# Input projection of a hybrid attention and recurrence layer: plain products against Strassen's scheme

## The edit

The 2,048 tokens are taken in two sets of 1,024. A group is 256 columns of one kind with one set: both are cut into quarters (half of the contraction by half of the rows or columns), and seven products of half the contraction take the place of eight. Their sums and differences come from GpSimd for the operands and from VectorE for the results. The seven token operands of set 0 are made before the first group; those of set 1 are made between groups of set 0, stored to memory (`h_operands`) and loaded in the last group of set 0. All results come out by features. Values (V, HI) are then turned to tokens by TensorE. For Q and K the squares are split into two parts and multiplied with a block-diagonal 128x128 matrix of ones, which leaves each head's sum in all of its 64 rows; root, reciprocal and scaling act on whole 128x512 tiles. The masks are made in later groups.

```diff
-    ORDER = (Q, K, HF, HQ, HG, HI, V)
+    LAYOUT = ((HF, 0), (V, 0), (Q, 0), (HF, 1), (Q, 1), (V, 1), (K, 0), (HI, 0), (K, 1), (HI, 1), (HQ, 0), (HQ, 1), (HG, 0), (HG, 1))
+    PER = len(LAYOUT)
+    GROUPS = 2 * PER
+    BANK_OF = (X, Y, Z, Y, V_BANK, X, V_BANK)
...
-                        nc.vector.reciprocal(qk_rrms[:, t, :], qk_rms[:, t, :]).then_inc(rrms_made, 1)
...
+            def take_root(g, tile):   # ScalarE
+                n, q = AUX[g, tile], count(normed, g, tile)
+                act.wait_ge(aux_done, n + 1)
+                nc.scalar.activation(aux[n % 2][:], aux[n % 2][:], ACT.Sqrt, bias=eps[:], scale=1.0 / DH).then_inc(rooted, 1)
...
+            def divide(g, tile):   # VectorE
+                n, q = AUX[g, tile], count(normed, g, tile)
+                dve.wait_ge(rooted, q + 1)
+                nc.vector.reciprocal(aux[n % 2][:], aux[n % 2][:]).then_inc(inverted, 1)
+                dve.wait_ge(inverted, q + 1)
+                nc.vector.tensor_tensor(res(g, tile), res(g, tile), aux[n % 2][:], ALU.mult).then_inc(divided, 1)
...
+            for g in range(GROUPS):   # VectorE
+                for pos in range(OPERANDS):
+                    if pos == 0:
+                        if g:
+                            make_c12(g - 1)
+                            if gated(g - 1):
+                                gate(g - 1, TILE12)
...
+                        if not opens_set(g):
+                            low(g, 2)
+                    if pos == 2:
+                        make_u2(g)
+                    if pos == 4:
+                        make_v2(g)
+                        make_c21(g)
+                    if opens_set(g):
+                        for i in LATE.get(pos, ()):
+                            if g == 0 or i > 3:
+                                low_b(set_of(g), i)
...
+                    if normed(g - 1):
+                        if pos < 3:
+                            square_low(g - 1, pos + 1)
+                        if 1 <= pos < 5:
+                            divide(g - 1, pos - 1)
+                        if 2 <= pos < 6:
+                            norm_low(g - 1, pos - 2)
+                    if not opens_set(g) and g + 1 < GROUPS and pos in (2, 4):
+                        low(g + 1, pos // 2 - 1)
+                    if pos == 5:
+                        make_c22(g)
...
+            def sum_squares(g, tile):   # TensorE
+                q, dst = count(normed, g, tile), aux[AUX[g, tile] % 2][:]
+                pe.wait_ge(sq_lo_made, q + 1)
+                open_aux(g, tile)
+                pe.matmul(dst, pair_ones[:], sq_hi[:, q % 2, :], start=True, stop=False)
+                pe.matmul(dst, pair_ones[:], side_lo[:, tile, :], start=False, stop=True).then_inc(aux_done, 1)
...
+            for t in range(PAIRS):   # TensorE
+                first_turn(t)
+            pe.wait_ge(first_upper, HALF_SLABS * PAIRS)
+            pe.wait_ge(first_lower, HALF_SLABS * PAIRS)
+            for g in range(GROUPS):
+                n, u = set_of(g), unit_of(g)
+                banks = (x_bank[g % 2], y_bank, z_bank, v_bank)
+                for pos in range(OPERANDS):
...
+                    elif pos == 6:
+                        pe.wait_ge(c22_made, g + 1)
+                    for s in range(HALF_SLABS):
+                        hi, lo = right(b_hi[pos], s), right(b_lo[:, pos, :], s)
+                        pe.matmul(dst, a_hi[:, pos, s, :], hi, start=opens and s == 0, stop=False, skip_group_check=True)
+                        pe.matmul(dst, a_hi[:, pos, s, :], lo, start=False, stop=False, skip_group_check=True)
+                        last = pe.matmul(dst, full_lo[g % 2][:, pos, s, :], hi, start=False, stop=s == HALF_SLABS - 1, skip_group_check=True)
+                    last.then_inc(prod_done, 1)
+                    if pos < 4 and turned_out(g - 1):
+                        turn_tokens(g - 1, pos)
+                    if pos < 4 and normed(g - 1):
+                        sum_squares(g - 1, pos)
```

More of the change, by code:

```diff
@@ L128, in _, with make_level_mask @@
                 part = slice(m * DH, (m + 1) * DH)
-                nc.vector.memset(pair_sel[part, m:m + 1], 1.0)
-def make_level_masks(nc, pool, masks, work, made):
+                nc.vector.memset(pair_ones[part, part].bitcast(F32), 1.0)
+def make_level_mask(nc, pool, masks, work, made, m):
     width = masks.shape[2]
     chunks = width // (P // 2)
[L137 to L161, removed]
@@ new lines, in make_level_mask @@
+    steps = 4 * m
+    if steps:
+        pool.wait_ge(made, steps)
+    if m == LOW_LEVELS:
+        nc.gpsimd.memset(work[:], 0.0).then_inc(made, 1)
+        pool.wait_ge(made, steps + 1)
+        view = work[:].rearrange("p (c n) -> p c n", n=P)
+        nc.gpsimd.affine_select(out=view, in_=view, compare_op=ALU.not_equal, fill=1.0, base=0, pattern=[[0, width // P], [-1, P]],
+                                channel_multiplier=1).then_inc(made, 1)
+        pool.wait_ge(made, steps + 2)
+        nc.gpsimd.tensor_copy(masks[:, LOW_LEVELS, :], work[:]).then_inc(made, 1)
+        return
@@ new lines, in make_level_mask @@
+    j = 1 << m
+    nc.gpsimd.memset(work[:], 1.0).then_inc(made, 1)
+    view = work[:].rearrange("p (a n j) -> p a n j", a=chunks, j=j)
+    for base, sign, end in ((0, 1, 0), (j - 1, -1, 1)):
+        pool.wait_ge(made, steps + end + 1)
+        nc.gpsimd.affine_select(out=view, in_=view, compare_op=ALU.is_ge, fill=0.0, base=base,
+                                pattern=[[0, chunks], [-sign * 2 * j, P // (2 * j)], [0, j]],
+                                channel_multiplier=sign).then_inc(made, 1)
@@ L164, in load_quadrants @@
+    pool.wait_ge(made, steps + 3)
+    nc.gpsimd.tensor_copy(masks[:, m, :], work[:]).then_inc(made, 1)
 def load_quadrants(sp, source, pair, dst, sem):
@@ L287, in load_features, with project, kind, set_of @@
     sp.dma_start(dst, scratch[:, b * TB:(b + 1) * TB].rearrange("(h p) n -> p h n", p=P)).then_inc(sem, 16)
-def project(nc, x, attn_g, w_in, q_g, k_g, ident, pair_sel, eps, out, masks, early, lambdas, subln_g, hgrn_g, w_out,
-            out_operands):
-    KH = KS // 2
+def project(nc, x, attn_g, w_in, q_g, k_g, ident, pair_ones, eps, out, h_operands, masks, early, lambdas, subln_g, hgrn_g, w_out, out_operands):
     Q, K, V, HQ, HF, HI, HG = range(7)
-    ORDER = (Q, K, HF, HQ, HG, HI, V)
[L296 to L308, removed]
+    LAYOUT = ((HF, 0), (V, 0), (Q, 0), (HF, 1), (Q, 1), (V, 1), (K, 0), (HI, 0), (K, 1), (HI, 1), (HQ, 0), (HQ, 1), (HG, 0), (HG, 1))
+    PER = len(LAYOUT)
+    GROUPS = 2 * PER
+    PAIRS = SEQ // P // 4
+    X, Y, Z, V_BANK = range(4)
+    BANK_OF = (X, Y, Z, Y, V_BANK, X, V_BANK)
+    TILE21, TILE11, TILE22, TILE12 = range(4)
+    PLACE = {TILE21: (1, 0), TILE11: (0, 0), TILE22: (1, 1), TILE12: (0, 1)}
+    STRETCH = 3
+    FIRST_PIECE, FIRST_MASK = PER, PER + 6
+    EARLY = {3: 0, 4: 1, 5: 2}
+    EARLY_LOW = {3: 0, 5: 1, 6: 2}
+    LATE = {0: (3,), 2: (4,), 3: (5,), 4: (6,)}
+    def kind(g):
+        return LAYOUT[g % PER][0]
+    def set_of(g):
+        return g // PER
+    def opens_set(g):
+        return g % PER == 0
+    def closes_set(g):
+        return g == PER - 1
+    def normed(g):
+        return 0 <= g < GROUPS and kind(g) in (Q, K)
+    def turned_out(g):
+        return 0 <= g < GROUPS and kind(g) in (V, HI)
+    def gated(g):
+        return 0 <= g < GROUPS and kind(g) in (HQ, HG)
+    def keeps(g):
+        return kind(g) not in (V, HI)
+    AUX = {}
+    for g in range(GROUPS):
+        if normed(g) or turned_out(g):
+            for tile in range(4):
+                AUX[g, tile] = len(AUX)
+    def count(test, end, tile=0, sides=4):
+        return sides * sum(1 for g in range(end) if test(g)) + tile
+    def r_stores(g):
+        return sum(1 for m in range(g % 2, g + 1, 2) if keeps(m))
+    def s_stores(g):
+        return sum(1 for m in range(g + 1) if not gated(m))
+    def squares_of(g):
+        if 0 < g < PER - 1 and (g - 1) % STRETCH == 0 and (g - 1) // STRETCH < PAIRS:
+            return (g - 1) // STRETCH
+        return None
+    def unit_of(g):
+        if 0 < g < PER - 1 and (g - 1) % STRETCH and (g - 1) // STRETCH < PAIRS:
+            return (g - 1) // STRETCH * 2 + (g - 1) % STRETCH - 1
+        return None
@@ L334, in project @@
-        turned = [a.bank(f"turned{b}") for b in range(2)]
-        qk_turned = [a.bank(f"qk_turned{b}") for b in range(2)]
-        first_banks = (prod, (*turned, *qk_turned))
+        with ExitStack() as raw:
+            r = Alloc(nc, raw, "proj")
+            b_raw = r.sb("b_raw", [P, OPERANDS, HALF_SLABS * TB])
+            full1 = r.sb("full_raw", [P, OPERANDS + 1, HALF_SLABS, P])
+            silu = r.sb("side", [P, 4, TB])
+        b_lo = a.sb("b_lo", [P, OPERANDS, HALF_SLABS * TB], F32R)
@@ new lines, in project @@
+        x_bank = [a.bank(f"x_bank{k}") for k in range(2)]
+        y_bank, z_bank, v_bank = a.bank("y_bank"), a.bank("z_bank"), a.bank("v_bank")
```

(202 more changed lines are left out.)

788 lines of the change are left out of this document (421 added, 367 removed).

## What the kernel has to compute

```python
h = rms_norm(x, attn_norm_g[l])
proj = jnp.einsum('bsd,de->bse', h, w_in[l])            # 1024 x 3584, seven kinds of 512 columns
qd, kd, vd, qr, fr, ir, gr = jnp.split(proj, SPLIT_POINTS, axis=-1)
qd = rms_norm(qd.reshape(B, S, 8, 64), q_norm_g[l]) * (64 ** -0.5)
kd = rms_norm(kd.reshape(B, S, 8, 64), k_norm_g[l])
...  # differential attention on qd, kd, vd
lf = jax.nn.log_sigmoid(fr); kr = -jnp.expm1(lf); qr = silu(qr)
...  # chunkwise gated recurrence on qr, kr, ir, lf; its result times silu(gr)
x = x + jnp.einsum('bse,ed->bsd', mix, w_out[l])
x = x + (silu(rms_norm(x, ffn_norm_g[l]) @ w_gate[l]) * (h2 @ w_up[l])) @ w_down[l]
```

## The kernel as it stood

| | before |
|---|---|
| time, median of 3 | 2686.16 us (2683.54 to 2689.57) |
| profiled execution, its own time | 2681.72 us |
| its span in the profile | 2680.0 us |
| granted TensorE clock, mean | 0.985 |
| TensorE matmul (PE) busy | 2564.3 us, 96% |
| VectorE (DVE) busy | 1577.8 us, 59% |
| ScalarE (ACT) busy | 1133.5 us, 42% |
| GpSimd (POOL) busy | 883.2 us, 33% |

### Its profile

The page is one execution under the profiler, slowest core; times in us unless marked ns, Lnnn a source line. Parts: engine busy times, 40 slices in busy tenths (PEclk is TensorE's granted clock), DMA queues, the critical chain, the costliest instruction groups (busy, mean ns, idle before and its releaser), DMA issues. The chain is left out here.

```text
span 2680.0 us, 39215 instructions
## 1 busy us (share of the span) xinstructions
PE 2564.3 (96%) x15720; PEld 2149.1 (80%) x15720; DVE 1577.8 (59%) x1943; ACT 1133.5 (42%) x1901; POOL 883.2 (33%) x597
## 2 busy tenths in 40 slices
PE   7999999999898989888999999999999999999999
PEld 6888888887787878786877888887888887888887
DVE  5434344342777787776566666667666666456653
ACT  4434334332567677675563222224232223322221
POOL 4001100000515051404446554554555452236300
PEclk9999999999899999998999999999999999999999
DMA  4755555484543434217784333335334335777763
GB/s 158 266 174 191 196 209 186 136 255 132 136 103 100 123 101 123 61 66 265 230 288 142 103 114 91 107 104 195 106 105 116 93 102 186 260 261 272 244 203 130
DMA packets 343909, 430.79 MB, mean 161 GB/s; under 512 B 19248, under 2 KB 212784, under 8 KB 341040
## 3 DMA queue, kind: packets, MB, share of 16 engines
q1 hardware_dynamic: 343728, 428.29, 50.8%
HBM read 301.87 MB, written 129.50 MB: 161 GB/s over the span
## 5 line engine op out<-in xcount | busy, mean ns | idle before, releaser
L629 DVE TENSOR_TENSOR proj_w_lo<-proj_w_raw,proj_w_hi 128x2048 fp32r<-128x2048 f32 x56 | 130.5, 2330 | 230.1 <-ACT proj_w_hi L529 230.1
L1916 ACT ACTIVATE feed_a_hi<-lend_shared 128x1024 fp32r<-128x1024 f32 (+1 forms) x78 | 93.7, 1202 | 282.2 <-PE feed_v_bank L2224 142.0
L1196 ACT ACTIVATE att_expo<-att_ring,att_neg_max 128x1024 f32<-128x1024 f32 (+4 forms) x192 | 165.1, 863 | 110.7 <-DVE att_neg_max L1317 74.6
L791 PE MATMUL proj_prod<-proj_w_hi,proj_h_lo 128*128 128x512 f32 x512 | 200.2, 391 | 0.0
L2222 PE MATMUL feed_y_bank<-feed_b_hi,feed_a_hi 128*128 128x512 f32 x416 | 165.6, 398 | 18.5 <-DVE feed_results L2075 9.9
L1916 ACT ACTIVATE feed_a_hi<-ahead_full 128x1024 fp32r<-128x1024 f32 (+1 forms) x78 | 93.4, 1202 | 187.5 <-PE feed_y_bank L2224 137.4
L2224 PE MATMUL feed_y_bank<-feed_b_hi,feed_a_lo 128*128 128x512 f32 x416 | 164.0, 394 | 0.0
L2039 DVE TENSOR_TENSOR feed_a_lo<-lend_shared,feed_a_hi 128x1024 fp32r<-128x1024 f32 (+1 forms) x78 | 145.9, 1871 | 30.0 <-ACT feed_a_hi L1916 30.0
L2222 PE MATMUL feed_v_bank<-feed_b_hi,feed_a_hi 128*128 128x512 f32 x416 | 162.8, 391 | 0.1
L2224 PE MATMUL feed_v_bank<-feed_b_hi,feed_a_lo 128*128 128x512 f32 x416 | 162.0, 389 | 0.0
L2223 PE MATMUL feed_v_bank<-feed_b_lo,feed_a_hi 128*128 128x512 f32 x416 | 161.8, 389 | 0.0
(11 more groups left out here) (336 smaller groups left out, 7381.5 us busy)
## 6 DMA issues: line engine op xcount, KB each, us to landing
proj_w_raw<-in_w_in_dram SPq DMA_DIRECT2D x56, 1024.0 KB, 6.5
lend_shared<-in_w_gate_dram SPq DMA_DIRECT2D x88, 256.0 KB, 4.0
ahead_full<-in_w_up_dram SPq DMA_DIRECT2D x88, 256.0 KB, 4.0
ff<-ahead_results SPq DMA_DIRECT2D x88, 256.0 KB, 2.6
ff<-ahead_ff_sum SPq DMA_DIRECT2D x66, 256.0 KB, 3.2
operands<-ahead_results SPq DMA_DIRECT2D x48, 256.0 KB, 3.1
lend_lent<-ff SPq DMA_DIRECT2D x28, 384.0 KB, 3.3
down_f_raw<-ff SPq DMA_DIRECT2D x28, 384.0 KB, 3.2
```

The costliest lines, as they stand in the source:

```text
L629: nc.vector.tensor_tensor(w_lo[n % 2][:], w_raw[n % 2][:], w_hi[n % 2][:].bitcast(F32), ALU.subtract).then_inc(w_lo_made, 1)
L791: last = pe.matmul(prod[t][:], lo[:, s, tile], wh[:, k, :], start=False, stop=stop)
L1196: nc.scalar.activation(expo[b][:, m, key:key + width], ring[:, bank * 512:bank * 512 + width], ACT.Exp, bias=neg_max[:, b, m:m + 1], accum ...
L1916: nc.scalar.activation(a_hi[:, first:end], full[g % 2][:, first:end], ACT.Copy).then_inc(a_hi_made, 1)
```

## On the chip

Change in run time: +5.5%.

The kernel became slower: 2835.17 us (median of four runs, 2831.9 to 2838.23) against 2687.86 us (four runs, one more than above), a ratio of 1.055 with a 95% interval of 1.0532 to 1.0569. The prediction had the direction, but 65 us of loss in place of 147, and the time lies above its range.

A forecast was written before the change was run, and what follows sets the result against it. TensorE was taken to bound the projection. Net TensorE saving -62, VectorE's work in eight groups +80, start +37, token halves and later mixing loads +10 gave +65, so 2751 us, 8 in 10 between 2705 and 2785.

The forecast's parts named there:

- 3.3 us for 128x512: Head normalisation on VectorE: estimated time of one widened reciprocal, 0.203 + 504 x 0.0061 us, from narrow rows.
- The rival: Wide reciprocal costs no more than another pass or hides under next products: -15 us, 2671 us; chance of faster 0.18.
- the term of 80 us for the heads: Groups after query or key groups: little overlap of VectorE and TensorE, about 10 us in each of 8, +80 us.
- VectorE's 29 us of work: Group after a query or key group: four reciprocals 13.1, seventeen passes 11.7, low parts 4.1 us.
- TensorE's 20.8: Same group on TensorE: 84 product and 8 ones matmuls, 20.8 us.
- The gain of 76 us: Projection on TensorE: 336 fewer product matmuls at 0.2265 us each, 76 us removed.
- The start: Before and in the first group: turning 1,024 tokens, 20 GpSimd passes (36 us), seven VectorE operand splits; +37 us.
- The change of token halves and the hand-over: Between token halves and into the mixing stage, whose loads come later: +10 us.
- 14.5 for the ones products: Projection on TensorE: 64 added matmuls with ones, 14.5 us.

## Afterwards

### Why the prediction was right in direction and too small

The kernel after takes 2835.2 us, 147 us more than before. The main cause is the normalisation of the heads, which now acts on whole 128x512 tiles on VectorE and holds the seven-product scheme up: with it left out altogether the kernel took 2699.2 us, 134 to 136 us less. The 32 wide reciprocals are over half of that: with a plain copy in their place it took 2755.3 us, 78 to 80 us less. How the other 55 us or so divide between VectorE's other wide passes, ScalarE's passes, the 64 ones products and the waits between them was not tried.

**The reciprocal.** The forecast worked 3.3 us for 128x512 out of reciprocals of 128x8 and 128x16. 3.36 us were measured, 6.3 ns for each further element ((3358 - 203) / 504), against 0.69 us for a pass that adds or scales the same tile. The rival, that a wide reciprocal costs no more than another pass or that its excess hides under the next products, is out: of the 85 us by which the copies were shorter, 78 to 80 showed in the time. The Trainium skill, "VectorE: DVE Perf Modes", section "First, the fixed hardware budget", says that the reciprocal runs as a hardware iterative divide with a repeat count of 8. The trace fits this: the reciprocal takes 4.9 times as long as an ordinary pass (3.36 against 0.69 us).

**The step that failed** is the term of 80 us for the heads: that each of the eight groups behind a query or key group (a group is seven products of twelve matmuls) lasts about as long as VectorE's 29 us of work in it, so about 10 us more than TensorE's 20.8. VectorE's work was sized well: in the group that runs from 569.8 to 608.9 us it was busy for 30.4 us. But the group took 39.0. The forecast itself said that the seventh product waits for a sum made after most of this work; the product then has to be added to it, and the 10 us are the difference of 8.2 and less than 2 for the product. Here the sum ended at 603.9 us, 33.9 after the start of VectorE's first pass, and the product took 4.9 us more: 2.7 at full pace, and the rest because the granted clock was 0.54 behind an idle of 5.97 us, half of 2.4 GHz for most of the product. VectorE's waits were left out too: it idles 3.3 us before the sum, the longest time 1.95 us for ScalarE's split of the squares. TensorE's other wait in these groups, 39.8 us in all for one of the two auxiliary banks, falls inside VectorE's 33.9 us and so is not added. In the other seven groups the seventh product starts 33.0 to 34.7 us after the first (40.7 in one) and takes 4.3 to 5.3. The eight groups took 317.0 us, 39.6 each, so 18.8 over the 20.8 that TensorE needs: 150 us in place of 80 (of which some 8 in one group are the held queue of loads, below). Without the heads' part they took 168.1 us, and three later groups (4, 10 and 18 of the 28, counted from 0) were 15 us longer, so that not all of this showed in the time.

One run shows that the order counts, and not only the amount of work. With the sum placed ahead of the last quarter's reciprocal and scaling, and the same work, the kernel took 2798.3 us, 33 to 37 us less; TensorE's wait before the seventh product fell from 64.3 to 22.7 us, and some of it came back as waits in the following groups. Another run shows that the clock is a small part: with extra matmuls in the waits of four of the eight groups, which held the clock in three of the four seventh products, the kernel took 2829.1 us, with an interval that overlaps the one of the kernel after; in the trace those four groups were 5 us shorter together. The Trainium skill, "TensorE: Matmul & The Clock Gate", section "HAM oscillation — how this bites in real kernels", tells of a kernel in which TensorE waits for data before each tile and falls back to the low clock every time. The trace agrees for the wait before the seventh product (granted clock 0.54 behind it), but here most of the price is the wait itself.

**The gain of 76 us** from 336 fewer products was not wrong: products follow each other every 0.227 us as before. It was spent within the scheme. The start was forecast at +37 and cost 35: the first product begins at 50.5 instead of 20.9 us, and the first group takes 24.8 instead of 19.0. That the size came out is partly luck: GpSimd's 20 passes took 28 us in place of 36, and 6 us of idle time between them made up for most of it. The change of token halves and the hand-over were forecast at +10 and cost 21: the groups on both sides take 26.6 and 28.5 us, 17 over two plain ones, and the next stage begins 6.4 us after the last product's start instead of 2.1.

**A cost that was not foreseen** is the queue of loads in the first half of the tokens: the load of the next raw tokens waits in it for its buffer and keeps the weights of a later group behind it. Without the heads' part and with that load placed behind the weights the kernel took 2677.9 us, 17 us less by the ratios than without the heads' part alone (26.8 us in the three groups concerned), level with the kernel before (ratio 0.9987, 0.997 to 1.0004). With the heads' part in place this was not tried.

Together: -76 + 35 + 21 + 17 + 135 = +132 of 147, the 135 being the part of the heads, forecast with 94.5 (80 and 14.5 for the ones products), and the 17 being taken from the kernel without it. The other 15 us are not assigned to one cause. In the run without the heads' part, groups 17 and 18 still hold 9 us above two plain ones (22.0 + 25.1 - 2 x 19.0), and why was not tried. That the seven products gain nothing clear of noise without the heads' part is thus shown; whether they could with a shorter start was not tried.

### What to carry to other kernels

When a result is spread over more elements so that no turning is needed (here head sums over 64 rows), price the slowest elementwise operation behind it at the new width from two narrow rows; the reciprocal here grew by 6 ns for each element of a partition. When an engine's work stands ahead of the instruction that frees a bank, add the product that waits for the bank to that work: the larger of two engines' sums is only a lower bound. And where one queue issues all transfers, a load that waits for its buffer should stand behind those whose buffers are free.

### What the runs showed of the hardware

VectorE and GpSimd hold each other up. The low part of the squares takes 0.69 us at 569.12 us and 584.37, where GpSimd rests, but 1.78 us at 574.34, where a GpSimd difference runs from 572.75 to 575.57; that one takes 2.82 us, against 1.30 for its neighbour at 570.25. The long VectorE pass and the two GpSimd passes, in the timelines of the two engines:

```profile
574.34 1.78 DVE L986 TENSOR_TENSOR proj_side_lo<-proj_side,early_k 128x512 fp32r<-128x512 f32 x1
...
570.25 1.30 POOL L170 TENSOR_TENSOR lend_shared<-lend_shared 128x512 f32<-128x512 f32 x1 [6.26 <-DMA lend_shared<-in_w_in_dram]
...
572.75 2.82 POOL L173 TENSOR_TENSOR lend_shared<-lend_shared 128x512 f32<-128x512 f32 x1
```

All of them read two tensors from SBUF. The Trainium skill, "SBUF — State Buffer", section "SBUF: two separate sides", says that the two engines share a pair of ports, and that a VectorE pass with two SBUF inputs or a GpSimd pass that reads SBUF, whichever starts first, holds it for the whole instruction while the other is blocked. The trace agrees: both become longer (by 1.1 and 1.5 us), and each by no more than about one operation of the other. Over the 32 low parts of the squares, 1.04 us on average in place of 0.69, this is 11 us of VectorE's time; how much of that reached the kernel's time was not tried.

A TensorE idle of 5.97 us left the following product of twelve matmuls at a distance of 0.43 us for most of its length (8 of them from 604.54 to 607.96 us), twice the 0.227 us at full clock.
